# Mixer rows transposed a block sooner and modulated in two halves, FFN-1 row norms moved to ScalarE, several loads re-ordered, last block in pieces

## The edit

`pre_act`, the ScalarE norm of the next tile's rows, is now used in every FFN-1 tile after the first that has a successor (from chunk 5, in tile 1 from chunk 8 as before) instead of `pre_gen`. `staged` can hold back its first use; in FFN 2's first tile `pre_gen` holds for 10 yields after its four loads. The w_out loads run two ahead. The mixer's transposing loads are issued one step sooner, and `modulate` does features 0 to 3 in the third step and 4 to 7 in the fourth before the projections; the first tiles' loads and modulation move within FFN 1's last tile. From step 11 on, rows are fetched two steps ahead. The last block of FFN 2 is worked in pieces of 512, 256 and 256 columns, with the reciprocal root on ScalarE (Ln, Exp) and the output stored in two halves.

```diff
--- before.py
+++ after.py
@@ -407,12 +407,15 @@
                                                              in1=bcol[:, r, :], op0=ALU.add, op1=ALU.add),
                      reads=[B_const, B_msc[r]], writes=[B_msc[r]])
 
-        def staged(items, use, ahead=2, rest=0, waits=()):
+        def staged(items, use, ahead=2, rest=0, waits=(), hold=0):
             pend = deque()
             for i, (src, B_src) in enumerate(items):
                 k = yield from xs_load(src, B_src, waits if i == 0 else ())
                 pend.append((k, i))
                 yield
+                if i == ahead:
+                    for _ in range(hold):
+                        yield
                 if len(pend) > ahead:
                     k, j = pend.popleft()
                     use(k, j)
@@ -467,7 +470,7 @@
                 if c == 7:
                     xs.free.append(kg)
                 xs.free.append(k)
-            yield from staged([(w_out_d[(c + 4) % 8], B_none) for c in range(8)], use, 1)
+            yield from staged([(w_out_d[(c + 4) % 8], B_none) for c in range(8)], use, 2)
 
         def stats(src, B_src, s):
             for h in range(2):
@@ -506,7 +509,7 @@
                     P.op("act", lambda e, v=v, sc=sc, sh=sh: e.activation(out=v, in_=v, func=AF.Identity, scale=sc, bias=sh),
                          reads=rd, writes=[B_H[hb][kc]])
 
-        def pre_gen(f, blks, done, waits=(), ahead=1):
+        def pre_gen(f, blks, done, waits=(), ahead=1, hold=0):
             a = 2 * f
             pend, stq = deque(), deque()
 
@@ -527,7 +530,7 @@
                 nr.free.append(kn)
                 done.append(blk)
             src = [(x_c[b], B_none) if f == 0 else (scr_x2[b], B_x2[b]) for b in blks]
-            for _ in staged(src, use, ahead, waits=waits):
+            for _ in staged(src, use, ahead, waits=waits, hold=hold):
                 yield
                 if pend:
                     yield from norm()
@@ -657,11 +660,11 @@
                 ready = []
                 for fc in range(fc0 if t == 0 else 0, NFC):
                     gateup(f, fc, nb * 128)
-                    if f == 0 and t == 1:
-                        if fc == 8:
+                    if f == 0 and t and not last:
+                        if fc == (8 if t == 1 else 5):
                             lanes["pre"].append(pre_act(tiles[t + 1], ready))
                     elif fc == (10 if first else max(5, fc0)) and not last:
-                        lanes["pre"].append(pre_gen(f, tiles[t + 1], ready, [(s_page[13], 16)] if first else (), 3 if f == 1 and t == 0 else 1))
+                        lanes["pre"].append(pre_gen(f, tiles[t + 1], ready, [(s_page[13], 16)] if first else (), *((3, 10) if f == 1 and t == 0 else (1, 0))))
                     g_hook(t, fc)
                     tick(2)
                 if first:
@@ -688,6 +691,8 @@
                 if not last:
                     while len(ready) < len(tiles[t + 1]):
                         tick()
+                if f == 1 and last:
+                    nb -= 1
                 xk = [fetch(f, blks[0])]
                 for b in range(nb):
                     bank = bk.get(2)
@@ -696,7 +701,7 @@
                         down_mm(f, b, 0, bank, 20, NFC)
                     else:
                         down_mm(f, b, 0, bank, 0, NFC)
-                    if b + 1 < nb:
+                    if b + 1 < len(blks):
                         xk.append(fetch(f, blks[b + 1]))
                     if b == 0 and not last:
                         load_hT(2 * f, tiles[t + 1], 0)
@@ -714,6 +719,43 @@
                         d_hook(b, 1)
                     if not (f == 0 and last and b == nb - 1):
                         tick(2)
+
+                if f == 1 and last:
+                    last_block(xk[nb], nb, blks[nb])
+
+        def last_block(k, b, blk):
+            finish_lane("post")
+            b0, b1 = bk.get(2), bk.get(2)
+            lg, Bg, _, lb, Bb, _ = LNP[2]
+            r, B = xs_t[k], xs.B[k]
+            s = stat_slot("post")
+            st = gsT[:, 0:24].rearrange("p (a s) -> p a s", s=6)
+            for bank, c0, w in ((b0, 0, 512), (b0 + 1, 512, 256), (b1, 768, 256)):
+                def mm(e, bank=bank, c0=c0, w=w):
+                    for fc in range(NFC):
+                        o = dn_off(1, fc) + c0
+                        ins = e.matmul(ps[:, bank, 0:w], lhsT=aT[:, fc, b * 128:(b + 1) * 128], rhs=W[:, o:o + w],
+                                       start=(fc == 0), stop=(fc == NFC - 1))
+                    return ins
+                P.op("pe", mm, reads=B_aT + B_page[0:11], writes=bp(bank))
+                P.op("dve", lambda e, bank=bank, c0=c0, w=w: e.tensor_tensor(out=ps[:, bank, 0:w], in0=ps[:, bank, 0:w], in1=gate[:, c0:c0 + w],
+                                                                           op=ALU.mult), reads=bp(bank) + [B_gate], writes=bp(bank))
+                P.op("dve", lambda e, bank=bank, c0=c0, w=w: e.tensor_tensor(out=r[:, c0:c0 + w], in0=ps[:, bank, 0:w], in1=r[:, c0:c0 + w],
+                                                                           op=ALU.add), reads=bp(bank) + [B], writes=[B])
+                for c in range(c0, c0 + w, 256):
+                    P.op("dve", lambda e, c=c: e.bn_stats(out=st[:, c // 256, :], in_=r[:, c:c + 256]), reads=[B], writes=[B_gsT])
+            P.op("act", lambda e: e.activation(out=small[:, 0:1], in_=small[:, 4:5], func=AF.Exp), reads=[B_const], writes=[B_const])
+            P.op("dve", lambda e: e.bn_aggr(out=mv[:, s, :], in_=st.rearrange("p a s -> p (a s)")), reads=[B_gsT], writes=[B_st[s]])
+            P.op("dve", lambda e: e.tensor_scalar_add(out=rs[:, s, 0:1], in0=mv[:, s, 1:2], scalar1=EPS_POST), reads=[B_st[s]], writes=[B_st[s]])
+            P.op("act", lambda e: e.activation(out=rs[:, s, 1:2], in_=rs[:, s, 0:1], func=AF.Ln), reads=[B_st[s]], writes=[B_rs[s]])
+            P.op("act", lambda e: e.activation(out=rs[:, s, 1:2], in_=rs[:, s, 1:2], func=AF.Exp, scale=-0.5), reads=[B_rs[s]], writes=[B_rs[s]])
+            P.op("dve", lambda e: e.scalar_tensor_tensor(out=r[:], in0=r[:], scalar=mv[:, s, 0:1], in1=lg[:], op0=ALU.subtract, op1=ALU.mult),
+                 reads=[B, B_st[s], Bg], writes=[B])
+            for h in range(2):
+                v, Bv = r[:, h * 512:(h + 1) * 512], Buf(f"tail{h}")
+                P.op("dve", lambda e, v=v, h=h: e.scalar_tensor_tensor(out=v, in0=v, scalar=rs[:, s, 1:2], in1=lb[:, h * 512:(h + 1) * 512],
+                                                                      op0=ALU.mult, op1=ALU.add), reads=[B, B_rs[s], Bb], writes=[Bv])
+                outs.append(P.op("sp", lambda e, v=v, h=h: e.dma_start(out=out_c[blk][:, h * 512:(h + 1) * 512], in_=v), reads=[Bv], dma=s_nn))
 
         def proj_qk(hb, blks, c):
             T = len(blks) * 128
@@ -982,17 +1024,16 @@
                     P.op("pool", lambda e: e.dma_start(out=W[:, 0:5 * PG], in_=w_in_d), writes=B_page[0:5], dma=s_page[0])
                 if fc == 7:
                     lanes["w"].append(fold_out())
-                if fc == 10:
+                if fc == 4:
                     while 2 not in nr.free:
                         tick()
                     nr.free.remove(2)
                     load_hT(1, [0], 2)
-                if fc == 13:
-                    load_hT(1, nxt_tile[0], 3)
                 if fc == 14:
                     modulate(1, 2, 1, "dddddddd")
-                if fc in (16, 17):
-                    modulate(1, 3, 4, "aaaaaaaa", range(4 * (fc - 16), 4 * (fc - 15)))
+                    load_hT(1, nxt_tile[0], 3)
+                if fc in (19, 20):
+                    modulate(1, 3, 4, "aaaaaaaa", range(4 * (fc - 19), 4 * (fc - 18)))
                 if fc == NFC - 1:
                     load(amat.rearrange("p s n -> p (s n)"), amat_d, B_am, s_am)
                     load(masks.rearrange("p s n -> p (s n)"), masks_d, B_am, s_am)
@@ -1005,6 +1046,7 @@
                 nr.free.append(2)
                 proj_qk(3, own, 4)
                 load_hT(1, nxt_tile[1], 4)
+                load_hT(1, nxt_tile[2], 0)
             elif (b, h) == (0, 1):
                 proj_qk(3, own, 0)
                 proj_qk(3, own, 1)
@@ -1063,8 +1105,9 @@
             pa, pb = plan[i] if t < 7 else ([], [])
             for kind, i_ in casts.get(n, ()):
                 (cast_gu if kind == "g" else cast_dn)(1, i_)
-            if n + 1 < NOWN:
-                fetch_x1(n + 1)
+            for m in range(n + 1, min(NOWN, n + (3 if n > 10 else 2))):
+                if m not in xk:
+                    fetch_x1(m)
             if prev is not None:
                 s = mix_stats(prev[0])
             if n + 2 < NOWN:
@@ -1077,6 +1120,10 @@
                 attend(n + 1, post)
             elif post:
                 post()
+            if t < 6 and i == 3:
+                modulate(1, t % 2, 4, "adadadad", range(4, 8))
+            if n == 27:
```

(9 more changed lines are left out.)

## The program it belongs to

```python
def layer(x, c):                     # x (4, 8192, 1024) f32, c (4, 1024) f32, one layer
    mod = (silu(c) @ w_ada + b_ada).reshape(b, 9, 1024)   # shift, scale, gate of three sub-layers
    h = LN(x) * (1 + sc1) + sh1                           # LN without affine, per row of 1024
    x = LN(ALPHA*x + 0.5*g1*((silu(h @ Wg1) * (h @ Wu1)) @ Wd1)) * ln1_g + ln1_b    # FFN 1, D_FF = 2816
    h = LN(x) * (1 + sc2) + sh2
    proj = h @ w_in                                       # 1280 columns: q 512, k 128, v 128, pool 512
    a = banded attention(q, k, v), window 128, 8 heads of 64, 2 KV heads, a sink logit per head
    m = causal means over 2, 4, 8, 16 tokens minus the token, a 128x128 map per group, a channel scale
    x = LN(ALPHA*x + g2*(concat(a, m) @ w_out)) * ln2_g + ln2_b                     # mixer
    h = LN(x) * (1 + sc3) + sh3
    return LN(ALPHA*x + 0.5*g3*((silu(h @ Wg3) * (h @ Wu3)) @ Wd3)) * ln3_g + ln3_b # FFN 2
```

## Where the time went without the edit

| | |
|---|---|
| time, median of 3 runs | 2307.57 us (2305.53 to 2329.25) |
| the profiled execution | 2298.0 us; its span on the slowest core 2296.3 us |
| TensorE busy in it | 2203.7 us (96%) |
| VectorE, ScalarE, GpSimd busy | 1239.1, 574.8, 374.8 us |
| TensorE without work at the start / after the last matmul | 24.95 us / from about 2275.9 us on |
| 1060 to 1360 us (mixer), TensorE busy by stretches of 60 us | 57.88, 58.14, 58.95, 57.52, 58.64 us |
| 1360 to 1420 us (end of the mixer, FFN 2 begins) | 53.70 us busy, granted clock 0.94 |
| chain that ended last | TensorE 86%, DMA 4%, VectorE 4% |

### Its profile

One profiled execution on the slowest core, in us unless ns is written; L12 is line 12 of the kernel. 1 busy time (PEld: TensorE's weight loads), 2 busy tenths in 40 slices (PEclk: granted clock), 3 DMA queues, 4 the chain that ended last, 5 costly groups with the idle time before them and its releaser, 6 DMA issues.

```text
span 2296.3 us, 31830 instructions; the slowest of 8 cores (2287.5 to 2296.3 us)
## 1 busy us (share of the span) xinstructions
PE 2203.7 (96%) x10900; PEld 1030.6 (45%) x10900; DVE 1239.1 (54%) x1965; ACT 574.8 (25%) x870; POOL 374.8 (16%) x436
## 2 busy tenths in 40 slices
PE   3999999999999999999999998999999999999996
PEld 1444344444444555554444443444444444444442
DVE  5307675757575664537777764535353535353514
ACT  3121311111111112145666661111111111111110
POOL 3001111201010110102444431001010101010101
PEclk8999999999999999999999999999999999999998
DMA  9994452535353332725996557303040303040300
GB/s 239 191 177 147 152 161 88 179 89 187 85 168 88 124 109 71 165 73 143 218 236 173 145 138 165 119 28 119 28 120 28 120 28 119 28 120 29 110 1 37
DMA packets 170142, 272.39 MB, mean 119 GB/s; under 512 B 106688, under 2 KB 106816, under 8 KB 169856
## 3 DMA queue, kind: packets, MB, share of 16 engines
q1 hardware_dynamic: 134768, 157.55, 24.7%
q0 software_dynamic: 26576, 97.79, 17.0%
q10 hardware_dynamic: 8640, 15.02, 1.8%
HBM read 207.40 MB, written 75.51 MB: 123 GB/s over the span
## 4 chain that ended last, share of the span: by engine, by line
PE 86%; DMA 4%; DVE 4%; issue 2%; SPq 1%; ACT 1%; POOL 1%; DVEq 0%; another core or an unknown queue 0%; ACTq 0%; POOLq 0%
PE ps L615 48%; PE ps L631 27%; PE ps L844 4%; PE ps L724 3%; PE ps L743 2%; DMA t_xs<-scr_x 1%; DVE t_stt L474 1%; SPq L350 1%; DMA t_W<-adaT 1%; DMA t_xs<-w_out 1%; POOL t_rs L479 1%; PE ps L784 1%; PE ps L764 0%; PE ps L791 0%; SPq L494 0%
## 5 line engine op out<-in xcount | busy, mean ns | idle before, releaser
L615 PE MATMUL ps<-t_hT,t_W 128*128 128x512 bf16 (+1 forms) x5952 | 1239.7, 371 | 19.0 <-DVE t_aT L623 14.8
L615 PEld LDWEIGHTS ps<-t_hT,t_W 128*128 128x128 bf16 x5952 | 581.8, 98 | 675.2 <-issue 36.8
L631 PE MATMUL ps<-t_W,t_aT 128*128 128x512 bf16 x2860 | 623.1, 380 | 5.5 <-DMA t_W<-wdn 3.0
L623 DVE TENSOR_TENSOR t_aT<-ps,t_sg 128x512 bf16<-128x512 f32 (+1 forms) x374 | 247.9, 665 | 568.0 <-ACT t_sg L622 562.1
L622 ACT ACTIVATE t_sg<-ps 128x512 bf16<-128x512 f32 (+1 forms) x374 | 215.4, 578 | 1352.7 <-PE ps L615 1116.3
L631 PEld LDWEIGHTS ps<-t_W,t_aT 128*128 128x128 bf16 x2860 | 279.8, 98 | 344.6 <-issue 10.7
L479 POOL TENSOR_TENSOR t_rs<-t_rs,t_mhalf 128x1 f32<-128x1 f32 x191 | 182.5, 956 | 1527.4 <-DVE t_rs L478 1527.2
L474 DVE BATCH_NORM_STATS2 t_stt<-t_xs 128x6 f32<-128x512 f32 x366 | 252.5, 691 | 47.7 <-DMA t_xs<-scr_x 14.0
L643 DVE TENSOR_TENSOR ps<-ps,t_gate 128x512 f32<-128x512 f32 x122 | 85.0, 697 | 216.1 <-PE ps L631 216.1
L506 ACT ACTIVATE t_hT<-t_hT,t_msc 128x512 bf16<-128x512 bf16 (+1 forms) x136 | 95.6, 782 | 114.6 <-DMA t_hT<-scr_n 114.6
L844 PE MATMUL ps<-t_W,t_aT 128*128 128x512 bf16 x512 | 115.7, 379 | 0.0
(11 more groups left out here) (120 smaller groups left out, 952.6 us busy)
## 6 DMA issues: line engine op xcount, KB each, us to landing
t_xs<-scr_x SPq DMA_DIRECT2D x92, 512.0 KB, 4.4
scr_x<-t_xs POOLq DMA_DIRECT2D x65, 512.0 KB, 3.5
t_xs<-x_c SPq DMA_DIRECT2D x61, 512.0 KB, 4.4
t_xs<-adaT SPq DMA_DIRECT2D x48, 512.0 KB, 4.4
t_W<-wgu POOLq DMA_DIRECT2D x44, 512.0 KB, 10.9
out_c<-t_xs POOLq DMA_DIRECT2D x32, 512.0 KB, 2.9
scr_n<-t_n ACTq DMA_DIRECT2D x57, 256.0 KB, 2.4
t_W<-wdn POOLq DMA_DIRECT2D x22, 512.0 KB, 47.3
```

The source lines that it names most:

```text
L615: ins = e.matmul(ps[:, b + gu, 0:T], lhsT=W[:, o:o + 128], rhs=hT[:, kc, 0:T], start=(kc == 0), stop=(kc == 7))
L623: P.op("dve", lambda e: e.tensor_tensor(out=aT[:, fc, 0:T], in0=ps[:, b + 1, 0:T], in1=sgt[:, i, 0:T], op=ALU.mult), reads=bp(b + 1) + [B_ ...
L631: ins = e.matmul(ps[:, bank, :], lhsT=aT[:, fc, b * 128:(b + 1) * 128], rhs=W[:, o:o + 512], start=(fc == 0), stop=(fc == NFC - 1))
```

## Measured

The kernel needs nearly the same time, 0.49% less.

The changed kernel takes 2295.5 us (median of 10 runs, 2290.75 to 2296.61), the kernel before, timed beside it, 2303.2 us (median of 10). The ratio is 0.9951 with a 95% interval of 0.993 to 0.9972: 0.5% faster, where 0.9% was forecast. The ratio is taken over the fast runs of both kernels (a slow one, such as the 2597.87 us of one run of the kernel before, is left out) and is not the quotient of these two medians, which differ by 7.7 us or 0.33%.

The account below looks back on a forecast made before the run. TensorE, busy 96% of the span, bounds the kernel; only its idle time can be won. 4 + 3.5 + 4.5 + 7 + 3.5 = 22.5 us, taken as 21, gives 2286.5 us, 0.9% less, between 2276 and 2301 us.

Parts of the forecast that it names:

- The mixer: Between 1060 and 1360 us, TensorE idles about 8.9 us, mostly behind four modulations; halving that burst wins 4.5 us.
- The start of FFN 2: TensorE's 6.30 us wait and 2.1 us of slow matmuls behind it, less a remainder, go with the hold: 7 us.
- FFN 1's first tile of three blocks: With row norms on ScalarE, VectorE falls behind less and TensorE's waits for it shrink: 4 us won.
- The w_out loads two ahead: Loading w_out two ahead hides most of TensorE's 3.79 us wait in FFN 1: 3.5 us won.
- The end: The 7.45 us chain from last gate product to last LN result shrinks to about 4: 3.5 us won.
- The strongest way to the other side: ScalarE's norm ahead of the silus makes TensorE wait in six further FFN-1 tiles, about 38 us: 2324 us; slower chance 0.05.

Follow-up runs that it names:

- the four kernels that keep the split: The changed kernel (ratio 0.9951) and three edits of it: mixer's transposing loads late again (0.9949), second modulation half behind the value projections (0.9951), no hold (0.9981).

## Looking back

### Why the prediction was right in its direction and too hopeful in its size

The main cause of the outcome: by the profiles the change wins about 17 us elsewhere and gives 10.15 back in the mixer, because the second half of the modulation (the scaling and shifting of a tile's rows) now stands on ScalarE right ahead of the next tile's key projection, and TensorE waits for it. With the modulation whole in the third step again and all else of the change kept, the kernel ran at 0.9892 of the time before (0.9855 to 0.9928), against 0.9951 (0.993 to 0.9972) with the split. The measured 2295.5 us lies within the stated 2276 to 2301 us, but 9 us above the 2286.5 us forecast. The shortfall is larger than that: the forecast took 21 us off 2307.57 us, and the kernel before, timed again beside the change, took 2303.2 us, so that 7.7 us of the 21 were won. That the time fell within the range, although one term came out with the other sign, is owed to the width of the range.

- **The mixer, forecast to win 4.5 us, lost 10.15.** This is the step that failed. The forecast took the 8.9 us that TensorE idled between 1060 and 1360 us for mostly waits behind the four scalings of the third step, and said: "Halving that burst should give back half". Only 0.41 and 0.30 us in each of two tiles, 1.42 us in all, stood behind that burst; most of the rest stood at the start of each tile. The split did take the 1.42 us away. But the forecast did not ask what stands behind the place to which half of the burst goes. In the fourth step two scalings of together 1.50 us came ahead of the value copy, which empties the PSUM bank that the key projection takes. Where a new tile had begun with waits of 0.17 to 1.43 us, it now began with 1.97 us, six times, 6.75 us more in all. Moving the scalings behind the copies left the wait as it was, now ended by the scaling, since the projection needs its rows too. The Trainium skill, "TensorE: Matmul & The Clock Gate", section "Architectural detail: the array is 16× 32×32, not 1× 128×128", says that ScalarE's and VectorE's queues are strictly first in, first out. The trace agrees: at 1163.74 us TensorE was at the output product, which comes behind the value projection, so the values were ready, yet ScalarE stood idle until 1164.48 us for an instruction issued earlier and made the copy only at 1168.20 us, behind the scalings.
- **The low clock was left out of that term.** After three of the six waits the granted clock fell to 0.50, that is 1.2 GHz, for over three microseconds, at 1.64 us a time: 4.9 of the 10.15 us. At the start of FFN 2 the forecast had counted such a cost. The Trainium skill, "TensorE: Matmul & The Clock Gate", section "What's actually happening", knows two states of the clock, 1.2 and 2.4 GHz. The trace agrees: slices of one microsecond in the mixer show 0.50 or 1.00, and other values only where the state changes. Which of the equal waits is followed by the low state, the runs do not explain.
- **The start of FFN 2, forecast 7 us, won 8.48.** VectorE no longer stands for 14.00 us before a statistic whose row is still loading. Without the hold of ten yields TensorE's wait came back at 7.22 us and the stretch took 58.21 us instead of 48.35.
- **FFN 1's first tile of three blocks, forecast 4 us, won about 3.5**: its beginning came 1.63 us earlier than before, the end of its gate/up 5.12 us. Two of its five waits for VectorE stayed, 1.37 and 0.48 us. On all eight cores the tile's gate/up took about 59.4 us instead of 62.9. That the ScalarE norm did it is read from the traces; it was not put back alone.
- **The w_out loads two ahead, forecast 3.5 us, won about 1.7.** The wait went from 3.79 to 2.73 us on the profiled cores, and a wait of 0.38 us ahead of it went away: 1.44 us of the 1.7. With one more load ahead the transfer still lands late on most cores: the longest wait was 2.0 to 4.2 us on the eight cores before and is up to 2.9 us now, so the gain of one core is a rough figure.
- **The end, forecast 3.5 us, won 2.0.** The chain from the last gate product became 2.37 us shorter, as 7.45 us turned into 5.08, but VectorE started on it 1.93 us after the last matmul: the pieces and the block ahead kept it busy. Their backlog was not in the sum, and it took 1.82 us of the gain back. The larger part of the 2.0 us, 1.47, came behind the last result, where the output is now stored in two halves. The w_out loads and the end, too, were not put back alone.
- **The strongest way to the other side did not come.** ScalarE's norm made no wait in the four-block tiles that got it; they still run without a gap. The waits of the tile that had it before are the same as they were, but for one of 0.37 us that is now 0.95 us.

The parts add up: 3.5 + 1.7 + 8.5 + 2.0 - 10.15 = 5.5 us, and the other 1.6 us of the profiled 7.1 arose in FFN 1's first two tiles, which the change does not touch. There the same wait of 2.58 us was followed by a down projection of 39.70 us before and of 38.15 us after. Which of the two follows varies from core to core: the longer one, 39.7 to 39.8 us, stood on five of the eight cores before and on three after.

### What to carry to other kernels

Before work is moved to where an engine seems to have time, look at what stands behind that place in its queue and which other engine waits for that; the share of idle time does not show it. A PSUM bank handed on at once couples the next matmul to the copy that empties it, so what stands ahead of that copy can be paid by TensorE: here 1.50 us of scalings lengthened its waits at the start of a tile by 0.5 to 1.8 us. Work that the same matmul needs anyway has to be done a step earlier, not merely in another order. A statistic issued before its row had landed held back all of VectorE for 14.00 us; holding the issue back cost nothing that the traces show and won 8 us.

### What the runs showed of the hardware

Equal waits did not cost equally. In the four kernels that keep the split, TensorE waited about 1.97 us (1.95 to 2.12) ahead of the key projection 192 times on the eight cores. Behind 114 of these waits the granted clock fell to half, three to five times on each core, at about 1.6 us of the stage a time. With the modulation whole in the third step, where the six waits are at most 0.45 us, it fell on no core in the mixer; in the kernel before it fell there on one core, behind a wait of 4.19 us. So six waits of 1.97 us made the stage on the slowest cores 10 to 13 us longer than before. In the tail, the reciprocal root took two ScalarE instructions of 0.20 us each, where GpSimd's power operation had taken 1.59 us; the table load for them, 1.28 us, was issued some 40 us ahead, off the path.
